# The down projections of an FFN's last two units, interleaved by token tile

## The chip, the core and the metric

The kernel runs on one core of a Trainium2 chip. The time is device microseconds of that core for one execution of the whole program. A core has a matrix engine (TensorE, PE in the rows), a vector engine (VectorE, DVE), a scalar engine (ScalarE, ACT), GpSimd (POOL) and a queue that only issues loads (SyncE, SP). Each runs its own instruction stream in order and they meet only at semaphores.

## The reference, cut to what matters

The program is one step of a four-layer network over 384 tokens (128 of a prompt, 256 of a sample), model width 1024. Every layer is a half-step FFN, a token mixer and another half-step FFN, so there are eight FFNs, f = 0 to 7. With the norm that comes ahead of it, one of them is

```python
def _half_ffn(x, m, j0, g, wg, wu, wd):
    h = _adanorm(x, g, m[:, :, j0], m[:, :, j0 + 1])
    f = (jax.nn.silu(h @ wg) * (h @ wu)) @ wd      # 1024 -> 2816 -> 1024
    return x + 0.5 * m[:, :, j0 + 2] * f
```

The mixers are a gated DeltaNet in layers 0 and 3, an attention in layer 1 and a pooling mixer in layer 2. So after f = 0 and 6 a DeltaNet input projection follows, after 2 the attention's, after 4 the pooling mixer's, after 1, 3 and 5 the next layer's first FFN, and after 7 only the final norm.

## The kernel before

**Units and parts.** The inner width 2816 is cut into 22 units of 128 channels. A unit's weights are three parts of 128x1024: part 0 is the gate's, part 1 the up projection's, part 2 the down projection's. SyncE loads them into `raw`, which has two slots that the units use in turn; `split_hi` and `split_lo` have the same two slots. ScalarE rounds a part to its high half (`round_part`, L729, `split_hi`) and VectorE subtracts to get the low half (`rest_part`, L1036, `split_lo`). The rounding of a part waits in `round_part` on the semaphore `part_done[q]`, until TensorE has finished with the part of the unit two before that has the same slot. A product is three matmuls, high by high and the two mixed ones (`three`, L1522).

**One unit.** TensorE makes gate (bank 6) and up (bank 7), 24 matmuls of 384 tokens each. Then ScalarE takes silu of the gate (L802), VectorE multiplies by up (L1118, `hidden`), ScalarE rounds that (L806, `hid_hi`) and VectorE makes the low half (L1120, `hid_lo`, which raises `hid_done`). While those run, TensorE makes the down projection of the unit before: three tiles of 128 tokens by two halves of 512 columns, three matmuls each, 18 in all, accumulated over all units in banks 0 to 5. So in `ffn` of TensorE the order is gate and up of unit k, down of unit k - 1, gate and up of unit k + 1; and at the end of an FFN gate and up of unit 21, down of unit 20, down of unit 21.

**The end of an FFN.** During the last down, TensorE raises `sub_done` behind tile 0 and behind tile 1 and `part_done[2]` behind tile 2. VectorE's `residual` waits for them tile by tile; for each tile it makes two products of bank and gate (L1146, `res_tmp`) and one of the two sums into `x` (L1149), while GpSimd makes the other (L598). Then comes the next norm: squares on ScalarE (L763), the root on GpSimd (L587, L588), scaling on VectorE (L1083), transposes on TensorE (L1546).

**The order on the other engines.** The next unit here is called the follower: the first unit of the phase that comes after the FFN. In the last body ScalarE's stream is: round parts 0 and 1 of the follower, silu, `hid_hi`, round part 2 of the follower. VectorE's is: rest of parts 0 and 1, `hidden`, `hid_lo`, rest of part 2, and only then `residual`. The follower takes the slot of unit 20, so part 2 of it waits for the down projection of unit 20:

```python
act.activation(hid_hi[:, par], hidden[:, par], ACT.Copy).then_inc(hid_hi_done, 1)
if nxt:
    round_part(nxt, 2)        # waits for part_done[2] of unit 20
...
dve.tensor_tensor(hid_lo[:, par], hidden[:, par], ...).then_inc(hid_done, 1)
if nxt:
    rest_part(nxt, 2)         # waits for the rounding above
```

Followers with fewer than three parts skip it: the pooling mixer's weights have two parts (f = 4), and f = 7 has no follower. In f = 0 alone, some steps of the next layers' modulation stand behind `rest_part(nxt, 2)`: products over `mod_raw` on VectorE (L376) and on GpSimd (L391), which ScalarE sums (L397).

Of the kernel before, what the change touches and what calls it, by code (L numbers as in the profile page):

```python
# [25 lines left out]
P = 128  # L26
# [5 lines left out]
NT = T // P  # L32
# [92 lines left out]
def build(nc, inp, out, stages=3 * DEPTH):  # L125
# [68 lines left out]
    def xT_base(r):  # L194
        return KT * (r - (r > 7))
# [5 lines left out]
    def place(name, shape, dtype=F32, at=None):  # L201
        size = int(np.prod(shape[1:])) * 4
        if at is None:
            at = top[0]
            top[0] += size + (-size) % 32
        assert at + size <= nc.sbuf_usable_end, (name, at + size, nc.sbuf_usable_end)
        return nc.alloc_sbuf_tensor_at(name, shape, dtype, offset=at)
# [28 lines left out]
    split_hi = place("split_hi", [P, 2, 3, PART], F32R)  # L236
    split_lo = place("split_lo", [P, 2, 3, PART], F32R)
# [9 lines left out]
    hid_hi = place("hid_hi", [P, 2, T], F32R, at=region_r + 42 * KB)  # L247
    hid_lo = place("hid_lo", [P, 2, T], F32R, at=region_r + 45 * KB)
# [35 lines left out]
    ps = [nc.alloc_psum_tensor(f"bank{i}", [P, 512], F32) for i in range(8)]  # L284
# [11 lines left out]
    hi_ready, lo_ready = sem("hi_ready"), sem("lo_ready")  # L296
    part_done = [sem(f"part_done{q}") for q in range(3)]
# [9 lines left out]
    sub_done, first_tap = sem("sub_done"), sem("first_tap")  # L307
    tr_ready, xn_ready, xT_ready = sem("tr_ready"), sem("xn_ready"), sem("xT_ready")
    silu_done, prod_done, hid_hi_done, hid_done = (sem(s) for s in ("silu_done", "prod_done", "hid_hi_done", "hid_done"))
# [94 lines left out]
    def bodies(eng, count, body):  # L404

        body(0, True, False)
        with eng.Fori(1, count - 1) as b:
            body(b, False, False)
        body(count - 1, False, True)
# [1106 lines left out]
    def _(pe):  # L1516
        def three(out, w_hi, w_lo, a_hi, a_lo, start, stop, weights_stationary=True):

            pairs = ((w_hi, a_hi), (w_hi, a_lo), (w_lo, a_hi))
            for i, (w, a) in enumerate(pairs if weights_stationary else ((w_hi, a_hi), (w_lo, a_hi), (w_hi, a_lo))):  # L1520
                lhsT, rhs = (w, a) if weights_stationary else (a, w)
                ins = pe.matmul(out, lhsT, rhs, start=start and i == 0, stop=stop and i == 2)  # L1522
            return ins
# [26 lines left out]
        def ffn(ph):  # L1550
            f = ph.index
            s0 = FT * f
            xb = xT_base(3 * (f // 2) + 2 * (f % 2))

            def down(unit, par, count, first, last):
                pe.wait_ge(hid_done, count)
                for t in range(NT):
                    for half in range(2):
                        c = slice(512 * half, 512 * half + 512)
                        tok = slice(t * P, (t + 1) * P)  # L1560
                        ins = three(ps[2 * t + half][:], split_hi[:, unit.slot, 2, c], split_lo[:, unit.slot, 2, c],
                                    hid_hi[:, par, tok], hid_lo[:, par, tok], first, last, weights_stationary=False)
                    if last and t < NT - 1:
                        ins.then_inc(sub_done, 1)
                ins.then_inc(part_done[2], 1)

            def body(b, first, last):
                for u in range(2):
                    k = u if first else ph.units - 2 + u if last else u
                    body_of = 0 if first or last else b  # L1570
                    unit = Unit(ph, k, body_of)
                    j = unit.local
                    if not (first and u == 0):
                        pe.wait_ge(silu_done, s0 + j)
                    for q, bank in ((0, BANK_GATE), (1, BANK_UP)):
                        pe.wait_ge(lo_ready, unit.split_count(q))
                        if q == 1 and not (first and u == 0 and f == 0):
                            pe.wait_ge(prod_done, s0 + j)
                        for kk in range(KT):
                            if first and u == 0 and q == 0:  # L1580
                                pe.wait_ge(xT_ready, xb + kk + 1)
                            w = slice(kk * P, (kk + 1) * P)
                            ins = three(ps[bank][:, 0:T], split_hi[:, unit.slot, q, w], split_lo[:, unit.slot, q, w],
                                        xT_hi[:, kk], xT_lo[:, kk], kk == 0, kk == KT - 1)
                        ins.then_inc(part_done[q], 1)
                    if first and u == 0:
                        continue
                    before = Unit(ph, k - 1, body_of)
                    pe.wait_ge(lo_ready, before.split_count(2))
                    down(before, (u - 1) % 2, s0 + j, first and u == 1, False)  # L1590
                    if last and u == 1:
                        down(unit, u, s0 + j + 1, False, True)

            bodies(pe, FT // 2, body)

        def proj_a(ph):
# [308 lines left out]
        for r in range(NORMS):  # L1905
            phs = by_stage[r]
            kind = phs[0].name[0]
            norm(r)
            if kind == "f":
                ffn(phs[0])  # L1910
            if kind == "a":
                proj_a(phs[0])
                delta_net(r // 3)
                tail(r // 3, phs[1], dn_o)
            if kind == "b":
                attention(phs[0])
                tail(r // 3, phs[1], at_o)
            if kind == "c":
                pooling(phs[0])
# [92 lines left out]
```

## Time and profile before

| | |
|---|---|
| three runs | 3816.53, 3821.39 and 3824.54 us, median 3821.39 |
| profiled execution | span 3821.7 us from the first to the last instruction, 54100 instructions |
| TensorE, matmuls | busy 3490.2 us, 91% |
| VectorE | busy 2808.5 us, 73% |
| ScalarE | busy 1598.7 us, 42% |
| GpSimd | busy 1245.6 us, 33% |
| mean granted TensorE clock | 0.964 |

No time is listed for the profiled execution apart from its span, which lies 0.3 us above the median of the runs. In the rows, a line is start and duration in us, engine, line of the kernel, operation, what is written and read, shapes and count; a bracket gives the idle time of the engine just before, and what ended it. Matmuls are pipelined, so what counts is the distance between their starts; their listed durations overlap.

### The profile page before, as it was taken

The numbers are of one execution on the slowest core, as the hardware profiler recorded it, in microseconds if no ns is written. First come the engines' busy times: TensorE is split into PE (matmuls) and PEld (weight loads), VectorE is DVE, ScalarE is ACT, GpSimd is POOL, SyncE is SP. The second block draws the span as 40 slices with busy tenths as digits, with TensorE's granted clock in tenths as the row PEclk, the third lists the DMA queues.
The fourth block names the chain that finished last, engine by engine and source line by source line (L and its number), as shares of the span: only waits on it lengthen the run. The fifth ranks groups of instructions, "written<-read, shape, count | busy, mean of one in ns | idle before, by whom it ended". The sixth has DMA issues, their size and how long they took to land.

```text
span 3821.7 us, 54100 instructions
## 1 busy us (share of the span) xinstructions
PE 3490.2 (91%) x19586; PEld 3226.6 (84%) x19586; DVE 2808.5 (73%) x3371; ACT 1598.7 (42%) x2650; POOL 1245.6 (33%) x683
## 2 busy tenths in 40 slices
PE   1999998997999999978999997899999998998998
PEld 0898888896998998957998996899899897886997
DVE  8889866776887787475886887788688776676333
ACT  3444552224444444354444443444444562224332
POOL 5445105552442342001441442344244004552000
PEclk9999999998999999989999998899999999998999
DMA  5455220002453454302553453255355230001332
GB/s 223 181 206 217 107 81 12 12 1 99 181 213 138 182 219 159 116 31 100 216 208 133 192 220 124 99 211 206 116 220 209 109 112 12 12 1 61 129 119 88
DMA packets 62833, 504.10 MB, mean 132 GB/s; under 512 B 6336, under 2 KB 14528, under 8 KB 16496
## 3 DMA queue, kind: packets, MB, share of 16 engines
q1 hardware_dynamic: 60432, 493.12, 33.2%
q0 software_dynamic: 2272, 9.22, 0.7%
q8 instruction: 86, 1.41, 0.1%
q14 instruction: 43, 0.35, 0.0%
HBM read 497.60 MB, written 4.72 MB: 131 GB/s over the span
## 4 chain that ended last, share of the span: by engine, by line
PE 80%; DVE 10%; POOL 3%; issue 2%; ACT 2%; DMA 0%; DVEq 0%; POOLq 0%; ACTq 0%
PE bank L1522 67%; PE bank L1684 9%; PE bank L1682 2%; DVE xT_lo L1095 1%; DVE res_tmp L1146 1%; POOL rstd L588 1%; DVE xT_hi L1094 1%; POOL rstd L587 1%; DVE mod_junk L376 1%; DVE split_lo L1036 1%; POOL work L647 1%; PE bank L1633 1%; DVE work L1296 0%; DVE at_small L1412 0%; POOL x L598 0%
## 5 line engine op out<-in xcount | busy, mean ns | idle before, releaser
L1522 PE MATMUL bank<-xT_hi,split_hi 128*128 128x384 f32 (+1 forms) x3344 | 1144.1, 342 | 29.1 <-DVE xT_lo L1095 26.4
L1522 PE MATMUL bank<-xT_lo,split_hi 128*128 128x384 f32 (+1 forms) x3344 | 1135.0, 339 | 0.0
L1522 PE MATMUL bank<-xT_hi,split_lo 128*128 128x384 f32 (+1 forms) x3344 | 1134.6, 339 | 0.0
L391 POOL TENSOR_TENSOR mod_prod<-mod_raw,cond 128x1024 f32<-128x1024 f32 x266 | 764.5, 2894 | 1090.4 <-ACT mod_prod L397 1021.3
L1036 DVE TENSOR_TENSOR split_lo<-raw,split_hi 128x1024 fp32r<-128x1024 f32 x644 | 768.5, 1222 | 286.2 <-ACT split_hi L729 286.2
L376 DVE SCALAR_TENSOR_TENSOR mod_junk<-mod_raw,cond 128x1024 f32<-128x1024 f32 x270 | 838.9, 3107 | 22.3 <-DVE mod_junk L376 21.5
L729 ACT ACTIVATE split_hi<-raw 128x1024 fp32r<-128x1024 f32 x644 | 653.7, 1051 | 400.7 <-DMA raw<-ffn_w 232.7
L1522 PEld LDWEIGHTS bank<-xT_hi,split_hi 128*128 128x128 f32 (+1 forms) x3344 | 631.0, 189 | 48.1 <-DVE xT_lo L1095 36.3
L1522 PEld LDWEIGHTS bank<-xT_lo,split_hi 128*128 128x128 f32 (+1 forms) x3344 | 630.9, 189 | 8.8 <-issue 0.4
L1522 PEld LDWEIGHTS bank<-xT_hi,split_lo 128*128 128x128 f32 (+1 forms) x3344 | 630.4, 189 | 1.1
L1522 PE MATMUL bank<-split_hi,hid_hi 128*128 128x512 f32 x1056 | 411.7, 390 | 7.7 <-DVE hid_lo L1120 7.7
L806 ACT ACTIVATE hid_hi<-hidden 128x384 fp32r<-128x384 f32 x176 | 92.4, 525 | 772.0 <-DVE hidden L1118 772.0
L1522 PE MATMUL bank<-split_lo,hid_hi 128*128 128x512 f32 x1056 | 411.4, 390 | 0.0
L1522 PE MATMUL bank<-split_hi,hid_lo 128*128 128x512 f32 x1056 | 411.3, 389 | 0.0
L1684 PE MATMUL bank<-work,work 128*128 128x128 f32 x2688 | 353.1, 283 | 32.9 <-DVE work L1296 27.9
L1684 PEld LDWEIGHTS bank<-work,work 128*128 128x128 f32 x2688 | 331.4, 195 | 42.0 <-issue 34.8
L397 ACT ACTIVATE mod_prod<-mod_prod 128x1024 f32<-128x1024 f32 x276 | 287.8, 1044 | 42.1 <-POOL mod_prod L391 42.1
L598 POOL TENSOR_TENSOR x<-x,res_tmp 128x512 f32<-128x512 f32 x36 | 45.9, 1274 | 674.9 <-DVE res_tmp L1146 674.9
L915 ACT ACTIVATE work<-bank 128x512 f32<-128x512 f32 x168 | 100.3, 597 | 372.8 <-PE bank L1682 372.8
L1522 PEld LDWEIGHTS bank<-split_hi,hid_hi 128*128 128x128 f32 x1056 | 198.5, 188 | 42.9 <-DVE hid_lo L1120 8.1
L1522 PEld LDWEIGHTS bank<-split_hi,hid_lo 128*128 128x128 f32 x1056 | 198.5, 188 | 41.4
L677 POOL TENSOR_TENSOR work<-work,level_mask 128x512 f32<-128x512 f32 x168 | 215.7, 1304 | 48.1 <-PE bank L1684 36.8
(208 smaller groups left out, 3735.2 us busy)
## 6 DMA issues: line engine op xcount, KB each, us to landing
raw<-ffn_w SPq DMA_DIRECT2D x176, 1536.0 KB, 7.6
mod_raw<-mod_w SPq DMA_DIRECT2D x134, 1024.0 KB, 4.8
raw<-a_in_w SPq DMA_DIRECT2D x20, 1536.0 KB, 6.4
raw<-b_in_w SPq DMA_DIRECT2D x8, 1536.0 KB, 6.5
mod_first<-mod_w SPq DMA_DIRECT2D x10, 1024.0 KB, 22.9
raw<-a_out_w SPq DMA_DIRECT2D x4, 1536.0 KB, 6.2
raw<-b_out_w SPq DMA_DIRECT2D x2, 1536.0 KB, 6.2
raw<-a_in_w SPq DMA_DIRECT2D x2, 1152.0 KB, 5.3
```

The lines of the kernel that those rows point to most:

```text
L376: eng.scalar_tensor_tensor(mod_junk[:], weights[:, t], 1.0, cond[:, c], ALU.mult, ALU.mult, accum_out=mod_column(layer, unit, t, c)).then_ ...
L391: eng.tensor_tensor(buf, weights[:, t], cond[:, 1], ALU.mult).then_inc(mod_count("mult", m, 1)[0], 1)
L397: eng.activation(buf, buf, ACT.Copy, accum_out=mod_column(layer, unit, t, 1)).then_inc(mod_count("act", m, 1)[0], 1)
L598: pool.tensor_tensor(x[:, t, 0:512], x[:, t, 0:512], res_tmp[:, 2 * t % 3], ALU.add).then_inc(res_pool, 1)
L677: pool.tensor_tensor(w[W_MASK + lev % 2][:], w[W_A][:], per_head(level_mask[:, d, lev]), ALU.mult).then_inc(dn_pool[d], 2 if from_nothing( ...
L729: act.activation(split_hi[:, unit.slot, q, 0:w], raw[:, unit.slot, q, 0:w], ACT.Copy).then_inc(hi_ready, 1)
L806: act.activation(hid_hi[:, par], hidden[:, par], ACT.Copy).then_inc(hid_hi_done, 1)
L915: act.activation(work[d][W_U][:].rearrange("p h c -> p (h c)"), ps[4 * d + 2][:], ACT.Copy).then_inc(dn_act[d], 1)
L1036: dve.tensor_tensor(split_lo[:, unit.slot, q, 0:w], raw[:, unit.slot, q, 0:w], f32(split_hi[:, unit.slot, q, 0:w]), ALU.subtract).then_inc ...
L1522: ins = pe.matmul(out, lhsT, rhs, start=start and i == 0, stop=stop and i == 2)
L1682: ins = pe.transpose(dst, lhsT(h), ident[:])
L1684: ins = pe.matmul(dst, lhsT(h), rhs(h), start=True, stop=True)
```

## The change

The last body of an FFN no longer makes the down projection of unit 20 and then that of unit 21. It waits until the hidden values of unit 21 are there, and then makes, for each token tile and column half, three matmuls of unit 20 and three of unit 21. `sub_done` is raised after 12 and after 24 of the 36 matmuls, where it was raised after 24 and after 30. `part_done[2]` of unit 20, raised after matmul 18 before, is raised by the last three matmuls of unit 20, which end with matmul 33. The other bodies and the other engines are not edited.

```diff
+            def down_part(unit, par, t, half, first, last):
+                c = slice(512 * half, 512 * half + 512)
+                tok = slice(t * P, (t + 1) * P)
+                return three(ps[2 * t + half][:], split_hi[:, unit.slot, 2, c], split_lo[:, unit.slot, 2, c],
+                             hid_hi[:, par, tok], hid_lo[:, par, tok], first, last, weights_stationary=False)
+
             def down(unit, par, count, first, last):
                 pe.wait_ge(hid_done, count)
                 for t in range(NT):
                     for half in range(2):
-                        ...
-                    if last and t < NT - 1:
-                        ins.then_inc(sub_done, 1)
+                        ins = down_part(unit, par, t, half, first, last)
                 ins.then_inc(part_done[2], 1)
+
+            def down_last_two(before, unit, count):
+
+                pe.wait_ge(lo_ready, unit.split_count(2))
+                pe.wait_ge(hid_done, count)
+                for t in range(NT):
+                    for half in range(2):
+                        one = down_part(before, 0, t, half, False, False)
+                        two = down_part(unit, 1, t, half, False, True)
+                    if t < NT - 1:
+                        two.then_inc(sub_done, 1)
+                one.then_inc(part_done[2], 1)
+                two.then_inc(part_done[2], 1)
...
                     before = Unit(ph, k - 1, body_of)
+                    if last and u == 1:
+                        down_last_two(before, unit, s0 + j + 1)
+                        continue
                     pe.wait_ge(lo_ready, before.split_count(2))
                     down(before, (u - 1) % 2, s0 + j, first and u == 1, False)
-                    if last and u == 1:
-                        down(unit, u, s0 + j + 1, False, True)
```

## Rows read from the trace of the kernel before

**Rows 1.** The page: TensorE's share, the chain that ended last, a group of matmuls.

```profile
PE 3490.2 (91%) x19586; PEld 3226.6 (84%) x19586; DVE 2808.5 (73%) x3371; ACT 1598.7 (42%) x2650; POOL 1245.6 (33%) x683
...
PE 80%; DVE 10%; POOL 3%; issue 2%; ACT 2%; DMA 0%; DVEq 0%; POOLq 0%; ACTq 0%
...
L1522 PE MATMUL bank<-split_hi,hid_hi 128*128 128x512 f32 x1056 | 411.7, 390 | 7.7 <-DVE hid_lo L1120 7.7
```

**Rows 2.** Timeline of TensorE at the end of FFN 1: matmuls 1, 18 and 36.

```profile
1201.92 0.39 PE L1522 MATMUL bank<-split_hi,hid_hi 128*128 128x512 f32 x1
...
1205.78 0.39 PE L1522 MATMUL bank<-split_hi,hid_lo 128*128 128x512 f32 x1
...
1209.86 0.39 PE L1522 MATMUL bank<-split_hi,hid_lo 128*128 128x512 f32 x1
```

**Rows 3.** Timeline of VectorE at the end of FFN 1.

```profile
1203.27 0.56 DVE L1120 TENSOR_TENSOR hid_lo<-hidden,hid_hi 128x384 fp32r<-128x384 f32 x1 [0.59 <-ACT hid_hi L806]
1207.30 1.23 DVE L1036 TENSOR_TENSOR split_lo<-raw,split_hi 128x1024 fp32r<-128x1024 f32 x1 [3.47 <-ACT split_hi L729]
1208.44 1.28 DVE L1146 TENSOR_TENSOR res_tmp<-bank,gate_bc 128x512 f32<-128x512 f32 x2
...
1213.46 1.27 DVE L1146 TENSOR_TENSOR res_tmp<-bank,gate_bc 128x512 f32<-128x512 f32 x2
```

**Rows 4.** Timeline of ScalarE at the end of FFN 1.

```profile
1206.20 1.06 ACT L729 ACTIVATE split_hi<-raw 128x1024 fp32r<-128x1024 f32 x1 [2.96 <-PE bank L1522]
```

**Rows 5.** Timeline of all engines at the end of FFN 0.

```profile
379.82 1.04 ACT L729 ACTIVATE split_hi<-raw 128x1024 fp32r<-128x1024 f32 x1
379.94 1.57 DVE L1120 TENSOR_TENSOR hid_lo<-hidden,hid_hi 128x384 fp32r<-128x384 f32 x1 [0.59 <-ACT hid_hi L806]
...
381.44 1.21 DVE L1036 TENSOR_TENSOR split_lo<-raw,split_hi 128x1024 fp32r<-128x1024 f32 x1
381.57 0.29 PEld L1522 LDWEIGHTS bank<-split_hi,hid_hi 128*128 128x128 f32 x1 [8.15 <-DVE hid_lo L1120]
381.57 0.80 PE L1522 MATMUL bank<-split_hi,hid_hi 128*128 128x512 f32 x1 [7.73 <-DVE hid_lo L1120]
...
382.04 6.16 POOL L391 TENSOR_TENSOR mod_prod<-mod_raw,cond 128x1024 f32<-128x1024 f32 x2 [0.94 <-ACT mod_prod L397]
...
382.58 3.39 DVE L376 SCALAR_TENSOR_TENSOR mod_junk<-mod_raw,cond 128x1024 f32<-128x1024 f32 x1
...
384.71 0.39 PE L1522 MATMUL bank<-split_lo,hid_hi 128*128 128x512 f32 x1
...
387.00 0.39 PE L1522 MATMUL bank<-split_hi,hid_lo 128*128 128x512 f32 x1
...
389.39 1.23 DVE L376 SCALAR_TENSOR_TENSOR mod_junk<-mod_raw,cond 128x1024 f32<-128x1024 f32 x1
...
391.81 1.28 DVE L1146 TENSOR_TENSOR res_tmp<-bank,gate_bc 128x512 f32<-128x512 f32 x2
```

**Rows 6.** Timeline of TensorE at the end of FFN 7: matmuls 1 and 24.

```profile
3795.12 0.39 PE L1522 MATMUL bank<-split_hi,hid_hi 128*128 128x512 f32 x1
...
3800.33 0.39 PE L1522 MATMUL bank<-split_hi,hid_lo 128*128 128x512 f32 x1
```

**Rows 7.** Timeline of VectorE at the end of FFN 7.

```profile
3796.47 0.56 DVE L1120 TENSOR_TENSOR hid_lo<-hidden,hid_hi 128x384 fp32r<-128x384 f32 x1 [0.59 <-ACT hid_hi L806]
3800.83 1.29 DVE L1146 TENSOR_TENSOR res_tmp<-bank,gate_bc 128x512 f32<-128x512 f32 x2 [3.81 <-PE bank L1522]
...
3805.86 1.27 DVE L1146 TENSOR_TENSOR res_tmp<-bank,gate_bc 128x512 f32<-128x512 f32 x2
```

**Rows 8.** Windows: busy time, instructions, granted clock, DMA share, GB/s after FFN 0's wait.

```profile
381.50:384.70 3.20, 3.13 (x7) 2.49 (x8) 3.20 (x3) 1.44 (x4) 2.66 (x1) 0.50 0.49 142
```

**Rows 9.** Timeline of TensorE in the DeltaNet, after two equal gaps.

```profile
632.29 1.13 PE L1684 MATMUL bank<-work,work 128*128 128x128 f32 x8 [2.37 <-DVE work L1296]
...
726.16 2.05 PE L1684 MATMUL bank<-work,work 128*128 128x128 f32 x8 [2.37 <-DVE work L1296]
```

More of the change, by code:

```diff
@@ L1558, in down @@
                     for half in range(2):
[L1559 to L1562, printed above, removed]
-                    if last and t < NT - 1:
-                        ins.then_inc(sub_done, 1)
-                ins.then_inc(part_done[2], 1)
+                        ins = down_part(unit, par, t, half, first, last)
+                ins.then_inc(part_done[2], 1)
+            def down_last_two(before, unit, count):
[9 more added lines that the diff above has]
+                two.then_inc(part_done[2], 1)
             def body(b, first, last):
```

## The prediction

> **What bounds the kernel now.** I read the page first. TensorE is busy 91% of the span, and 80% of the chain that ended last is its own; VectorE has 10%, DMA 0% [rows 1]. So the time is set by TensorE's stream and by the places where it stops for VectorE. The change touches one such place, the end of each of the eight FFNs, so I read the timelines there, engine by engine, and asked at each what ends last.
>
> At the end of FFN 1 TensorE doesn't stop: 36 down matmuls start between 1201.92 and 1209.86, 7.94 us in 35 steps, 0.227 us a step [rows 2]. Under the first 18 of them runs the work that the last 18 need: `hidden`, `hid_hi` and `hid_lo`, until 1203.27 + 0.56 = 1203.83 [rows 3]. That is the cover that the old order gives. Over the whole run TensorE waited only once for `hid_lo` ahead of a down projection, 7.7 us [rows 1], in FFN 0 [rows 5].
>
> What the reader is to see next is on VectorE. Its residual starts at 1208.44, straight behind `split_lo`, the low half of the follower's part 2, which starts at 1207.30 after a wait for ScalarE [rows 3]. ScalarE's `split_hi` starts at 1206.20, released by TensorE [rows 4]: 0.42 us behind the start of matmul 18 at 1205.78, the last of unit 20. So the residual is not set by `sub_done` but by the release of unit 20's slot: TensorE, ScalarE, VectorE, residual. FFNs 1, 2, 3, 5 and 6 have this pattern, each with `split_hi` 4.28 us behind the first down matmul. FFN 0 has it with the modulation steps behind. FFNs 4 and 7 have no part 2 to prepare, and there the residual follows matmul 24 by 0.50 us [rows 6, 7].
>
> From the start of the residual on the time is a series on VectorE (2.51 us for each tile, 1208.44 to 1213.46 for two [rows 3]) and then the norm; TensorE is done at about 1210.3 and waits. What moves the start of the residual moves all that follows.
>
> **The change, part by part.** (1) The wait for `hid_done` now stands ahead of all 36 matmuls. The `hidden` chain itself is not edited. It ends at 1203.83, and in FFN 0 a matmul starts 0.06 us behind the end of `hid_lo` (381.51 to 381.57 [rows 5]). So the first down matmul starts at 1203.89 where it started at 1201.92: 1.97 us of bare wait. The weights for the first matmul then load with nothing beside them: between 0 and 0.29 us, the length of that load in FFN 0 [rows 5]; I take 0.1, since matmuls and loads of later pairs overlap. Together 2.07 us. The number of matmuls and their sizes stay, and the new wait for `lo_ready` comes earlier in VectorE's order than `hid_lo`, so it costs nothing.
>
> That weight load and its matmul both start at 381.57 and both end their idle time on `hid_lo` [rows 5], so the load was not moved ahead of the wait. The Trainium skill ("TensorE: Matmul & The Clock Gate", Architectural detail: the array is 16× 32×32, not 1× 128×128) says that TensorE can pull a weight load ahead of matmuls in flight; were that so here too, the 0.1 would be nil and the sum 0.7 us smaller.
>
> (2) The release of unit 20's slot moves from matmul 18 to matmul 33. That one starts at 1203.89 + 0.1 + 32 x 0.227 = 1211.25, and `split_hi` 0.42 behind it at 1211.67 instead of 1206.20: 5.47 us later. Queued behind it on ScalarE is only the norm; queued behind `split_lo` on VectorE is the whole residual. From there the steps are as before: 1.10 us to `split_lo`, 1.14 us more to the residual, so that starts at 1213.9. The last matmul starts at 1211.9 and is done by then, so all three tiles are ready, the residual runs without a pause, and everything behind it is 5.47 us late. Five FFNs: 27.3 us.
>
> The same page and section call the queues of ScalarE and VectorE strictly first in, first out. By that rule no residual can pass a waiting `split_lo`; it speaks against the change, and the 3.47 us that VectorE sat idle ahead of `split_lo` [rows 3] agree. A queue that let the residual pass would give rival (b).
>
> (3) FFN 0. Here `hid_lo` ends late for its own reasons and TensorE waits already; it starts at 381.57 as before. Its first 7 steps took 3.14 us, and matmul 18 starts at 387.00 [rows 5]. `split_hi` of part 2 started at 379.82, since unit 20 had long been done. Now it follows matmul 33: 387.00 + 15 x 0.227 + 0.42 = 390.82, 11.0 us later. Behind it stand `split_lo`, four modulation products on VectorE and, through ScalarE's sums, two on GpSimd; all move with it. `split_lo` itself had waited for `hid_lo`, not for ScalarE, and can gain up to 0.6 us of that. A product next to GpSimd's took 3.39 us, one alone 1.23 [rows 5]. If none met GpSimd, four would take about 5.1 in place of 9.2 us, 4.1 less; if a third one met it, 2.1 more. So between 11.0 - 0.6 - 4.1 = 6.3 and 13.1; I take 11.0, because both sides move by about the same and meet again.
>
> (4) FFNs 4 and 7. The first matmul moves from 3795.12 to 3796.47 + 0.56 + 0.06 = 3797.09, and 0.1 for the load. Tile 0 is ready at 3797.19 + 11 x 0.227 + 0.50 = 3800.19, tile 1 at 3802.91, tile 2 at 3797.19 + 35 x 0.227 + 0.50 = 3805.64. VectorE, at 2.51 us a tile, is free each time 0.2 us before. So the third tile starts at 3805.64 where it started at 3805.86 [rows 7]: 0.2 us earlier in each, 0.5 in both. This is all that the earlier `sub_done` buys where nothing stands in front of it.
>
> **The sum.** 27.3 + 11.0 - 0.5 = 37.8 us. On the span of 3821.7 that is 3859.5; the median of the runs shown is 0.3 lower, so 3859.2 us, or 1.0% slower.
>
> **The rivals.** (a) The clock falls in the new gap. In FFN 0, after its long wait, the first 7 steps took 3.14 us, against 7 x 0.227 = 1.59: 1.55 us lost, at a granted clock of 0.50 (1.2 GHz) after 7.7 us without a matmul [rows 5, 8]. The new gap is shorter, 1.9 us. In the DeltaNet two equal gaps of 2.37 us ended differently, one with eight matmuls in 1.13 us, the other in 2.05 [rows 9]; of ten such gaps there, eight were followed by 1.13 us. Ahead of our gap TensorE is busier than there, so I take no loss for the forecast. If all seven lost it: 7 x 1.55 = 10.9 more, 3870 us.
>
> (b) Not slower: the residual doesn't stay behind `split_lo`, because unit 20's slot is released early. Then tile 0 of FFN 1 starts at 1203.99 + 11 x 0.227 + 0.50 = 1206.99 and tile 2 at 1212.43 instead of 1213.46, 1.0 us gained in each of five, 0.5 in FFNs 4 and 7, and nothing in FFN 0, whose modulation steps end at 391.81 anyway. About 5.6 us gained: 3816 us, which is 0.15% and within 0.2%, about what a measurement of this kernel can tell from no change. It decides when `split_hi` starts before 1206.99 - 2.24 = 1204.75, within 0.9 us of the first matmul. For it speaks only that the release is a count that I read from the code; against it, that the order in the code puts matmul 33 there.
>
> (c) The delay is partly taken up later. If the phase behind an FFN waited for a load or for GpSimd and not for the norm, a later residual would cost less. For it: a mixer's first weights come with a new kind of load behind FFNs 0, 2 and 6. Against it: DMA has 0% of the chain [rows 1]. If it took up all of these three: 37.8 - 11.0 - 2 x 5.47 = 15.9 us, 3837 us.
>
> **How the numbers follow.** Forecast 0.73, (a) 0.14, (c) 0.08, (b) 0.05. The low end: no weight load to wait for (0.7 less) and FFN 0 at 6.3 (4.7 less) give 3853.8; the three runs scatter by some 3 to 5 us, so 3851. The high end: (a) with FFN 0 at 13.1, 3872. This leaves out (b) and (c), 13 in 100. Slower by over 0.2%: forecast, (a) and (c), 0.95. Within 0.2%: most of (b), 0.04. Faster: 0.01.
>
> **What the profile of the changed kernel would show.** TensorE with a gap of about 1.9 us ahead of the down matmuls of FFNs 1 to 7, ended by `hid_lo`, eight such waits in all where there was one. `split_hi` of part 2 about 0.4 us behind matmul 33 of 36, some 7.8 us behind the first, where it was 4.28. Residuals of FFNs 1, 2, 3, 5 and 6 straight behind `split_lo`, with the last down matmul already done. In FFN 0 some 10 us of idle VectorE between `hid_lo` and `split_lo`. In FFN 7 res_tmp in three pairs 2.7 us apart. I am wrong if a residual starts ahead of `split_lo`, if `split_hi` starts while many down matmuls are still to come, or if the phases behind the FFNs take less time than before.

## The result, and the profile after

The changed kernel takes 3868.89 us (median of four runs, 3866.68 to 3872.29) against 3820.51 us (four runs) before: ratio 1.0125, interval 1.0111 to 1.0139, 48.4 us slower. The forecast was 3859, the range 3851 to 3872. The profiled execution has a span of 3865.2 us.

TensorE's waits in the changed kernel; the columns are total us, times and the longest one:

```profile
PE bank L1532 <- DVE res_tmp L1146: 28.5, 15, 11.4
...
PE bank L1522 <- DVE hid_lo L1120: 25.1, 8, 11.9
```

Before, `hid_lo` held TensorE once, for 7.7 us [rows 1]; now it does so at the end of all eight FFNs. TensorE's first matmuls behind the FFN, which take the banks over, wait more for `res_tmp`, too: 28.5 us in 15 waits, where it was 8.0 us in 5.

The end of FFN 1 after the change, ScalarE, then VectorE:

```profile
1212.82 0.52 ACT L806 ACTIVATE hid_hi<-hidden 128x384 fp32r<-128x384 f32 x1 [4.34 <-DVE hidden L1118]
1223.45 1.06 ACT L729 ACTIVATE split_hi<-raw 128x1024 fp32r<-128x1024 f32 x1 [10.11 <-PE bank L1522]
```
```profile
1213.37 0.56 DVE L1120 TENSOR_TENSOR hid_lo<-hidden,hid_hi 128x384 fp32r<-128x384 f32 x1 [0.59 <-ACT hid_hi L806]
1224.55 1.23 DVE L1036 TENSOR_TENSOR split_lo<-raw,split_hi 128x1024 fp32r<-128x1024 f32 x1 [10.61 <-ACT split_hi L729]
1225.69 1.28 DVE L1146 TENSOR_TENSOR res_tmp<-bank,gate_bc 128x512 f32<-128x512 f32 x2
...
1230.69 1.27 DVE L1146 TENSOR_TENSOR res_tmp<-bank,gate_bc 128x512 f32<-128x512 f32 x2
```

The order is that of [rows 3, 4]: the residual starts as soon as `split_lo` ends, and `split_lo` as soon as `split_hi` does. Only the release comes later. VectorE now sits idle for 10.61 us ahead of `split_lo`, where it was 3.47 us. Tile 0 is complete with matmul 12, which starts at 1218.26 in the rows below, 6.3 us ahead of `split_lo`. From `hid_lo` to the third tile of the residual it is 1230.69 - 1213.37 = 17.32 us, against 1213.46 - 1203.27 = 10.19 before: 7.13 us later, not 5.47.

TensorE in the same place shows the other 1.66 us:

```profile
1211.85 0.34 PE L1522 MATMUL bank<-xT_hi,split_lo 128*128 128x384 f32 x1
1214.08 0.47 PE L1522 MATMUL bank<-split_hi,hid_hi 128*128 128x512 f32 x1 [1.89 <-DVE hid_lo L1120]
1214.39 0.39 PE L1522 MATMUL bank<-split_lo,hid_hi 128*128 128x512 f32 x1
1214.62 0.52 PE L1522 MATMUL bank<-split_hi,hid_lo 128*128 128x512 f32 x1
1214.93 0.63 PE L1522 MATMUL bank<-split_hi,hid_hi 128*128 128x512 f32 x1
1215.36 0.63 PE L1522 MATMUL bank<-split_lo,hid_hi 128*128 128x512 f32 x1
...
1218.26 0.40 PE L1522 MATMUL bank<-split_hi,hid_lo 128*128 128x512 f32 x1
1218.50 0.39 PE L1522 MATMUL bank<-split_hi,hid_hi 128*128 128x512 f32 x1
...
1223.03 0.39 PE L1522 MATMUL bank<-split_hi,hid_lo 128*128 128x512 f32 x1
```

The gap is 1.89 us. Behind it the first step from start to start is 0.31 us (the first weight load) and the second 0.23, the old rate; then the steps grow to 0.43 us for seven matmuls: the clock fell to its half, behind the gap and not in it. The last row is matmul 33, which releases unit 20's slot, and `split_hi` starts 0.42 us behind its start. The windows of 4.3 us from the first down matmul of FFNs 1 to 7 (the number before the last two columns is the granted clock):

```profile
1214.00:1218.30 4.30, 4.22 (x12) 3.37 (x13) 0.00 (x0) 0.00 (x0) 0.00 (x0) 0.60 0.00 0
1518.10:1522.40 4.30, 4.25 (x12) 3.41 (x13) 0.00 (x0) 0.00 (x0) 0.00 (x0) 0.60 0.00 0
2061.80:2066.10 4.30, 4.25 (x19) 3.56 (x20) 0.00 (x0) 0.00 (x0) 0.00 (x0) 1.00 0.02 4
2364.10:2368.40 4.30, 4.29 (x12) 3.38 (x13) 0.00 (x0) 0.00 (x0) 0.00 (x0) 0.61 0.26 109
2715.70:2720.00 4.30, 4.30 (x12) 3.41 (x13) 0.00 (x0) 0.00 (x0) 0.00 (x0) 0.61 0.00 0
3019.80:3024.10 4.30, 4.21 (x12) 3.35 (x13) 0.00 (x0) 0.00 (x0) 0.00 (x0) 0.60 0.00 0
3838.60:3842.90 4.30, 4.28 (x12) 3.43 (x13) 0.00 (x0) 0.00 (x0) 0.00 (x0) 0.62 0.02 4
```

In six of seven it is 0.60 to 0.62, a stretch that is mostly at 1.2 GHz and starts and ends at 2.4; these windows hold 12 matmuls. FFN 3 kept 1.00, with 19. FFN 3 is also the one whose residual came 5.53 us later than before.

The third tile of the residual, counted from the start of `hid_lo`, in us, before and after:

| FFN | 0 | 1 | 2 | 3 | 4 | 5 | 6 | 7 |
|---|---|---|---|---|---|---|---|---|
| before | 16.87 | 10.19 | 10.18 | 10.19 | 9.39 | 10.19 | 10.19 | 9.39 |
| after | 28.44 | 17.32 | 17.35 | 15.72 | 10.97 | 17.33 | 17.31 | 10.95 |
| later by | 11.57 | 7.13 | 7.17 | 5.53 | 1.58 | 7.14 | 7.12 | 1.56 |

The sum of the last row is 48.8 us, next to 48.4 between the medians. The two spans differ by 43.5 only, and the changed kernel's profiled run, 3867.0 us, lies 1.9 us below its median. The missing 5 us lie where nothing was edited: FFN 0 is over 2.2 us sooner, the attention took 235.3 us between two residuals (238.2 before), the pooling mixer 48.6 (50.3). Such stretches vary from one profile to the next in all kernels below, the attention's from 235.3 to 239.0, and not with the lateness of the residual ahead: e8, whose residuals are 2.7 us sooner than before, has 235.3 as well.

### The profile page after: what moved, and what is told of

The parts are those of the page before. It is cut to its first block, busy times and chain, and to the rows that moved or that the text cites. A ratio compares the mean times of both kernels' runs of the same rounds, so it can differ in the third digit from the quotient of the medians.

```text
span 3865.2 us, 54100 instructions
## 1 busy us (share of the span) xinstructions
PE 3496.0 (90%) x19586; PEld 3227.5 (84%) x19586; DVE 2809.9 (73%) x3371; ACT 1598.9 (41%) x2650; POOL 1245.2 (32%) x683
## 3 DMA queue, kind: packets, MB, share of 16 engines
q8 instruction: 86, 1.41, 0.2%
## 4 chain that ended last, share of the span: by engine, by line
PE 81%; DVE 10%; POOL 3%; issue 2%; ACT 2%; DMA 0%; DVEq 0%; POOLq 0%; ACTq 0%
PE bank L1522 68%; PE bank L1699 9%; PE bank L1697 2%; DVE xT_lo L1095 1%; POOL rstd L588 1%; DVE res_tmp L1146 1%; DVE xT_hi L1094 1%; POOL rstd L587 1%; DVE mod_junk L376 1%; DVE split_lo L1036 1%; POOL work L647 1%; PE bank L1648 1%; DVE work L1296 0%; DVE at_small L1412 0%; ACT split_hi L729 0%
## 5 line engine op out<-in xcount | busy, mean ns | idle before, releaser
L677 POOL TENSOR_TENSOR work<-work,level_mask 128x512 f32<-128x512 f32 x168 | 215.8, 1304 | 48.4 <-PE bank L1699 37.1
```

The source lines that it names most:

```text
L677: pool.tensor_tensor(w[W_MASK + lev % 2][:], w[W_A][:], per_head(level_mask[:, d, lev]), ALU.mult).then_inc(dn_pool[d], 2 if from_nothing( ...
```

## The experiments

Theory A was that of the prediction, with the clock as the part to be settled. The runs take the change apart, fill its gap, and take the queue on VectorE away.

**The late release alone** (e1). The old order, with the release of unit 20 raised by matmul 33. `held` is set for the down projection of unit 20 in the last body, and the lines that pass it are not shown.

```diff
+                        if last and t == NT - 1 and half == 0:
+                            ins.then_inc(part_done[2], 1)
                     if last and t < NT - 1:
                         ins.then_inc(sub_done, 1)
-                ins.then_inc(part_done[2], 1)
+                if not held:
+                    ins.then_inc(part_done[2], 1)
```

> The old order (unit 20, then unit 21, no new wait), with one part of the change alone: the semaphore that frees unit 20's slot is raised by matmul 33 of 36 and not by matmul 18. Theory A (the residual is queued on VectorE behind the low half of the follower's part 2, and that waits for the release): residual of FFNs 1, 2, 3, 5 and 6 later by 15 x 0.227 = 3.4 us, FFN 0 later by 6.9 us, FFNs 4 and 7 unmoved, TensorE without a gap; in all 24 us, about 3844 us. Rival B (only the wait for the hidden values and the clock behind it cost time, the release is hidden under the residual): no change, 3820 us.

Measured 3849.23 us, ratio 1.0071 (1.0054 to 1.0088). In FFN 1 on VectorE:

```profile
1211.51 0.56 DVE L1120 TENSOR_TENSOR hid_lo<-hidden,hid_hi 128x384 fp32r<-128x384 f32 x1 [0.59 <-ACT hid_hi L806]
1218.93 1.23 DVE L1036 TENSOR_TENSOR split_lo<-raw,split_hi 128x1024 fp32r<-128x1024 f32 x1 [6.87 <-ACT split_hi L729]
1220.07 1.28 DVE L1146 TENSOR_TENSOR res_tmp<-bank,gate_bc 128x512 f32<-128x512 f32 x2
```

From `hid_lo` to the residual 8.56 us where it was 5.17: 3.4 us later, as expected, in all five; FFN 0 is 6.1 us later (6.9 expected), FFNs 4 and 7 not at all. That makes 23 us; the median is 27 us up (interval 21 to 34). TensorE does the same matmuls in the same order without a gap, so a semaphore raised 15 matmuls later costs this by itself. Rival B falls.

**The wait alone** (e2). The old order and the old release, the wait for `hid_done` of unit 21 ahead of both downs.

```diff
+                    if last and u == 1:
+                        pe.wait_ge(hid_done, s0 + j + 1)
                     down(before, (u - 1) % 2, s0 + j, first and u == 1, False)
```

> The old order and the old release behind matmul 18, with the other part of the change alone: the wait for the hidden values of unit 21 stands ahead of all 36 down matmuls. Theory A: the gap (1.97 + 0.1 us) and the loss at the lower clock behind it (1.6 us where it comes) move the residual by about 3.7 us in each of FFNs 1 to 7, and FFN 0 by 7.6 us, 33 us in all, about 3854 us. Rival B (wait and clock are the whole of it): the same as the changed kernel, about 3869 us. If the clock does not fall: 22 us, 3843 us.

Measured 3854.87 us, ratio 1.0087 (1.0070 to 1.0104), as theory A has it, and 14 us below the changed kernel, so the wait is not the whole. The third tile came 2.14, 2.13 and 2.14 us later in FFNs 1, 3 and 7 and 3.70 to 3.75 us in FFNs 2, 4, 5 and 6: a bare wait of 2.1 us (1.97 + 0.1 in the prediction), and 1.6 more where the clock fell. The FFN ends add up to 29.5 us and the median rose by 33 (interval 27 to 40), so the time alone would not tell the four falls from the seven that were expected. The two parts overlap in FFN 0 (6.1 and 8.2 alone, 11.6 together) and don't add up there.

**The queue taken away** (e3). The changed kernel, with the low half of the follower's part 2 behind the residual in FFNs 1 to 6.

```diff
-                    if nxt:
+                    if nxt and not (last and u == 1 and f):
                         rest_part(nxt, 2)
...
             residual(r, Unit(phs[-1], phs[-1].units - 1))
+            if kind == "f" and phs[0].index:
+                nxt = following(Unit(phs[0], phs[0].units - 1))
+                if nxt:
+                    rest_part(nxt, 2)
```

> The changed kernel, but in FFNs 1 to 6 the low half of the follower's part 2 is made behind the residual on VectorE, not ahead of it. Theory A: the residual no longer waits for the release; its third tile starts about 11.0 us behind hid_lo where it was 10.2 before the change, so 0.8 us late in four or five FFNs, 1.6 us in FFNs 4 and 7, and FFN 0, which keeps its order, 11.6 us late: 18 us in all, about 3839 us. Rival B: no gain against the changed kernel, about 3869 us. Rival C (interleaving two units in one bank slows the matmuls or VectorE's reads of the banks): well over 3839 us, with res_tmp or the matmuls longer than before.

Measured 3837.45 us, ratio 1.0041 (1.0027 to 1.0055): 31 us less than the changed kernel by an edit of VectorE's order alone. VectorE in FFN 1:

```profile
1216.03 0.56 DVE L1120 TENSOR_TENSOR hid_lo<-hidden,hid_hi 128x384 fp32r<-128x384 f32 x1 [0.59 <-ACT hid_hi L806]
1219.83 1.29 DVE L1146 TENSOR_TENSOR res_tmp<-bank,gate_bc 128x512 f32<-128x512 f32 x2 [3.24 <-PE bank L1526]
...
1225.36 1.29 DVE L1146 TENSOR_TENSOR res_tmp<-bank,gate_bc 128x512 f32<-128x512 f32 x2 [0.26 <-PE bank L1526]
```

The third tile was at 9.33 us (FFNs 1, 3, 6, clock kept) and at 10.90 to 10.95 (FFNs 2, 4, 5, 7, clock fallen). Neither rival holds: 3.80 us from `hid_lo` to the residual in FFN 1 is what 12 matmuls at full rate give, so sharing a bank between two units costs nothing that the rows show.

**The gap filled** (e5). Eight matmuls into the gate's bank, whose result nothing reads.

```diff
+                if f:
+                    pe.wait_ge(hid_done, count - 1)
+                    pe.wait_ge(silu_done, count)
+                    for i in range(8):
+                        pe.matmul(ps[BANK_GATE][:], hid_hi[:, 0, 0:P], split_hi[:, before.slot, 2, 0:512], start=True, stop=True)
                 pe.wait_ge(hid_done, count)
```

> The changed kernel with eight extra matmuls of 512 columns in FFNs 1 to 7, between the up projection and the wait for the hidden values, into the gate's bank, which nothing reads any more; 8 x 0.227 = 1.8 us, less than the gap, so they delay nothing by themselves. Theory A with the clock as the missing part: the gap shrinks to about 0.2 us, the granted clock stays at 1.00, each residual comes 5.5 us later than before and not 7.15, 1.6 us gained in six FFNs, about 3859 us. Rival C (not the gap but the interleaving slows the first down matmuls): no change, 3869 us.

Measured 3861.25 us, ratio 1.0102 (1.0085 to 1.0119). Windows of the fill and of the 36 down matmuls in FFN 1:

```profile
1213.70:1215.50 1.80, 1.80 (x9) 1.22 (x7) 1.10 (x2) 0.53 (x1) 0.00 (x0) 1.00 0.00 0
1215.60:1224.00 8.40, 8.40 (x36) 6.64 (x36) 0.00 (x0) 0.61 (x1) 0.00 (x0) 1.00 0.00 0
```

The clock stays at 1.00. The third tile is 5.46 to 5.50 us later in FFNs 1, 2, 3, 5 and 6, 0.1 us sooner in FFNs 4 and 7, 11.4 us later in FFN 0: 38.6 us, where the prediction's sum without the clock was 37.8. The median is 7.6 us below the changed kernel's; the two intervals just overlap, so it is the FFN ends and the clock that decide. The rival, that the interleaving slows the matmuls, falls.

**Cover kept, queue as before** (e7). Nine matmuls of unit 20 run first, so the wait costs nothing; the rest is interleaved, in FFNs 1 to 7. In `ORDER` each entry is unit (0 for unit 20, 1 for 21), tile and half, three matmuls each.

```diff
+    ORDER = ((0, 0, 0), (0, 0, 1), (0, 1, 0), (1, 0, 0), (1, 0, 1), (0, 1, 1),
+             (1, 1, 0), (1, 1, 1), (0, 2, 0), (0, 2, 1), (1, 2, 0), (1, 2, 1))
...
+                for i, (which, t, half) in enumerate(ORDER):
+                    if i == 3:
+                        pe.wait_ge(lo_ready, unit.split_count(2))
+                        pe.wait_ge(hid_done, count)
...
```

> The order with nine matmuls of cover in FFNs 1 to 7, but the low half of the follower's part 2 ahead of the residual as before. Theory A: the release comes with matmul 30, 29 x 0.227 + 0.42 = 7.0 us behind the first, so the residual starts at 9.2 us where it was 6.5: 5 x 2.7 = 13.6 us lost, 4 us gained in FFNs 4 and 7: about 3830 us, without any gap or fall of the clock. Rival B (no gap, no loss): 3816 us or less.

Measured 3830.38 us, ratio 1.0025 (1.0014 to 1.0035), as expected: an order without a gap that finishes tile 0 sooner is still slower, because unit 20 ends later (third tile 2.8 us later in five FFNs, 1.9 sooner in two).

**The queue alone** (e6) and **both** (e4). e6 is the kernel before with e3's edit, e4 is e7 with it.

> The kernel before, and only the low half of the follower's part 2 moved behind the residual in FFNs 1 to 6. Theory A: the residual starts with tile 0, at matmul 24 + 0.50 = 5.7 us behind the first down matmul and not at 6.5: 5 x 0.8 = 4 us gained, about 3816 us. Rival B: no change.

> From the kernel before, in FFNs 1 to 7: nine matmuls of unit 20 first (tile 0 and half of tile 1), as cover for the hidden values of unit 21; then tile 0 of unit 21, the rest of tile 1 of both, tile 2 of both; and the low half of the follower's part 2 behind the residual. FFN 0 stays as before. Theory A: tile 0 is ready 14 x 0.227 + 0.50 = 3.7 us behind the first down matmul, VectorE then sets the pace at 2.51 us a tile, the third tile starts at 8.7 us where it was 11.5 (10.7 in FFNs 4 and 7): 5 x 2.8 + 2 x 2.0 = 18 us gained, about 3802 us. Rival B: nothing to gain at the release, at most 3816 us.

Measured 3823.79 us (e6; ratio 1.0005, 0.9996 to 1.0015) and 3810.70 us (e4; 0.9970, 0.9961 to 0.9979). The FFN ends did what was expected: the third tile 0.78 us sooner in e6, 2.7 and 1.9 sooner in e4. But e6 gained nothing, and e4 10.5 us instead of 18. From the third tile of the residual to the third xhat (the scaled tile of the next norm) it took 7.08 to 7.10 us in each of the five, where it was 6.25. GpSimd in FFN 1 of e6 shows why:

```profile
1217.35 0.51 POOL L587 TENSOR_SCALAR rstd<-sumsq 128x1 f32<-128x1 f32 x1
1217.95 1.41 POOL L588 TENSOR_TENSOR rstd<-rstd,neg_half 128x1 f32<-128x1 f32 x1
1219.44 0.75 POOL L587 TENSOR_SCALAR rstd<-sumsq 128x1 f32<-128x1 f32 x1
1220.28 0.55 POOL L588 TENSOR_TENSOR rstd<-rstd,neg_half 128x1 f32<-128x1 f32 x1
```

The first root took 1.41 us, the next 0.55: it ran beside VectorE's `split_lo` (1217.74 to 1218.95). GpSimd's three roots are a series, so the third xhat came 0.83 us late. That is all that e6 had won, and 4 of the 7.5 us that e4 lacks; where the others went is not shown.

**The low half in the norm** (e9 alone, e8 with the cover). `rest_part` moves out of the last body, as in e3, and to behind the third xhat, where VectorE idled 1.57 us and GpSimd's roots are done.

```diff
+            if r and by_stage[r - 1][0].name == "ffn" and by_stage[r - 1][0].index:
+                ended = by_stage[r - 1][0]
+                rest_part(following(Unit(ended, ended.units - 1)), 2)
             for k in range(KT):
```

> The kernel before with that move of the low half alone. Theory A: the residual starts 0.8 us sooner in FFNs 1, 2, 3, 5 and 6, the root stays at 0.57 us, 4 us gained, about 3817 us. Rival: given back as in the version with it straight behind the residual, 3821 us or more.

> The order with nine matmuls of cover in FFNs 1 to 7, and the low half of the follower's part 2 not straight behind the residual but in the norm, behind the third xhat, where VectorE idles 1.6 us before the first xT_hi. Theory A, with the loss found behind the residual put down to that subtraction next to GpSimd's root (1.41 us in place of 0.57, the third xhat 0.75 us late in five FFNs): the root stays at 0.57 us, the residuals end as early as with the low half straight behind them, 2.7 us early in five FFNs and 1.9 in two, and nothing is given back: 17 us gained, about 3804 us. Rival (the loss has another cause, as a load that goes out later): no better than that version, about 3811 us.

Measured 3802.79 us (e9; ratio 0.9944, 0.9930 to 0.9957) and 3785.50 us (e8; 0.9904, 0.9888 to 0.9919): 14 and 18 us better than expected, so theory A was not all. The FFN ends fit (third tile at 9.40 and 7.51 us); the surplus lies mainly ahead of FFNs 2, 4 and 6, where the stretch from the residual to the `hid_lo` of the next FFN's last unit fell from 286.3 to 286.7 us to 281.2 to 281.4. Before, VectorE and GpSimd in the norm ahead of FFN 2:

```profile
1223.77 0.35 DVE L1094 CAST xT_hi<-scratch 128x384 fp32r<-128x384 f32 x1
1224.16 0.56 DVE L1095 TENSOR_TENSOR xT_lo<-scratch,xT_hi 128x384 fp32r<-128x384 f32 x1
1224.63 2.53 DVE L1094 CAST xT_hi<-scratch 128x384 fp32r<-128x384 f32 x1
1227.20 2.58 DVE L1095 TENSOR_TENSOR xT_lo<-scratch,xT_hi 128x384 fp32r<-128x384 f32 x1
```
```profile
1224.56 4.80 POOL L391 TENSOR_TENSOR mod_prod<-mod_raw,cond 128x1024 f32<-128x1024 f32 x2 [4.88 <-PE bank L1546]
```

and GpSimd in e9:

```profile
1231.52 4.94 POOL L391 TENSOR_TENSOR mod_prod<-mod_raw,cond 128x1024 f32<-128x1024 f32 x2 [11.31 <-DMA mod_raw<-mod_w]
```

SyncE's loads, before and in e9:

```profile
1208.70 0.34 SPq L500 DMA_DIRECT2D raw<-ffn_w  x1
1209.41 0.34 SPq L506 DMA_DIRECT2D mod_raw<-mod_w  x1
```
```profile
1222.31 0.34 SPq L500 DMA_DIRECT2D raw<-ffn_w  x1
1223.03 0.34 SPq L506 DMA_DIRECT2D mod_raw<-mod_w  x1
```

Before, two of VectorE's steps took 2.5 us where their like take 0.35 and 0.56, beside GpSimd's modulation product. In e9 that product waits for its load: the load of the unit two behind the follower, which needs the follower's low halves, and the modulation load queued behind it on SyncE go out 12.3 us later, counted from the last `hid_lo`, and the collision is gone. In e6 they went out later, too, but by 7.9 us, and the product still met two such steps. The edit had not aimed at that, so e10 tested it alone and e11 together with the rest (theory D).

**GpSimd made to wait** (e10: the kernel before; e11: e8), in FFNs 1 to 6.

```diff
             pool.wait_ge(tr_ready, KT * (3 * (f // 2) + 2 * (f % 2)) + KT)
+            if f:
+                pool.wait_ge(xT_ready, xT_base(3 * (f // 2) + 2 * (f % 2)) + KT)
```

> The kernel before, with one wait more: in FFNs 1 to 6 GpSimd begins the first modulation product only when VectorE has made the last xT_lo of the norm. Theory D (the gain that the low half in the norm brought beyond the residual is that the modulation load goes out 14 us later, so that GpSimd's product no longer runs beside VectorE's xT_hi and xT_lo): no xT_hi or xT_lo of 2.5 us in place of 0.36 and 0.56, 4.2 to 4.9 us gained in each of six FFNs, about 27 us, 3795 us, with FFN ends as before. Rival (the gain comes from the order of the loads themselves): no change, 3821 us.

> All that helped together: nine matmuls of cover, the low half of the follower's part 2 in the norm, and GpSimd's wait. Theory D: FFNs 2, 4 and 6 have that gain already, FFNs 1, 3 and 5 add 4.2 to 4.9 us each: about 13 us below the version without the wait, 3772 us. Rival: 3785 us.

Measured 3789.67 us (e10; ratio 0.9916, 0.9900 to 0.9933) and 3777.47 us (e11; 0.9880, 0.9864 to 0.9897). The norm ahead of FFN 2 in e10, VectorE, then GpSimd:

```profile
1220.06 0.35 DVE L1096 CAST xT_hi<-scratch 128x384 fp32r<-128x384 f32 x1
1220.44 0.56 DVE L1097 TENSOR_TENSOR xT_lo<-scratch,xT_hi 128x384 fp32r<-128x384 f32 x1
1220.92 4.56 DVE L1038 TENSOR_TENSOR split_lo<-raw,split_hi 128x1024 fp32r<-128x1024 f32 x2
```
```profile
1221.43 6.31 POOL L391 TENSOR_TENSOR mod_prod<-mod_raw,cond 128x1024 f32<-128x1024 f32 x2 [9.79 <-DVE xT_lo L1097]
```

In each of the six norms ahead of FFNs 1 to 6 one `xT_hi` and one `xT_lo` took 2.5 to 2.6 us before; in e10 none does. With FFN ends as before (third tile at 10.20 us), the six stretches from a residual to the next in which these norms lie are 4.4 to 5.3 us shorter each, 29.8 us in all, and the one ahead of FFN 7, which has no such wait, is the same: theory D holds, at a little more than the 27 us expected. The rest of the 35 us between the medians lies, in the profile, where nothing was edited. The product now meets two `split_lo`, which take 4.56 us where they took 2.35, but there TensorE does not wait for them.

e11 is the best version, 47 us below the kernel before, and 91 below the changed one. It gained 8 us on e8 and not 13: ahead of FFNs 1, 3 and 5 it has the 4.6, 4.8 and 5.5 us, but the first DeltaNet, attention and pooling stretches were 1.9, 2.1 and 1.8 us longer in that profile; whether by chance is not shown.

## Why the prediction was right, and where it was off

**Right in the mechanism.** The step that decided, part 2 of the change, is shown three times: the late release alone costs 3.4 us in each of five FFNs (e1); with the low half out of VectorE's way, 31 of 48 us go (e3); with cover and without a gap, the late release still makes the kernel slower (e7). Rival (b), not slower, fails: `split_hi` starts at 1223.45, 0.42 us behind matmul 33. Rival (c), that a later phase takes the delay up, fails: the sum over the FFN ends is 48.8 us and the time rose by 48.4. The attention and the pooling mixer were shorter in the profile, which the prediction had named as a sign of being wrong; but they are as short in kernels whose residuals came sooner than before, so the delay is not what shortened them.

One row does not carry what the prediction put on it. It took the 3.47 us that VectorE sat idle ahead of `split_lo` [rows 3] as agreeing that no residual passes a waiting `split_lo`. But matmul 24, the last of tile 0, started at about 1207.14, and a residual follows it by 0.50 us [rows 6, 7]: at about 1207.6 `split_lo` had already started, and no residual had been ready to pass it. The rows that show it are those after the change: tile 0 complete at about 1218.8, VectorE idle until 1224.55.

**Right in the sizes, but for one.** The bare wait was to be 2.07 us and was 2.13 to 2.14 where the clock held (e2). The first weight load added 0.08 us (starts 1214.08 and 1214.39, 0.31 us apart instead of 0.227) where 0.1 was taken. Five FFNs at 5.47 us: 5.53 in the one that kept its clock, 5.46 to 5.50 with the gap filled. FFN 0 at 11.0: 11.57; 13 matmuls ran at the lower clock behind its longer wait where 7 had, which put `split_hi` 1.4 us later than worked out. Of that, 0.5 us came back because `split_lo` no longer waited for `hid_lo`, as the lower bound had it, and 0.3 in the modulation products behind it. FFNs 4 and 7 at -0.2: -0.1 with the gap filled.

**The step that failed** is "so I take no loss for the forecast" in rival (a). The two gaps of the DeltaNet [rows 9] gave the right question and the wrong answer: eight of eleven gaps of 2.36 to 2.37 us in that trace kept the clock (the prediction counted ten), but in the three kernels that have our gap of 1.8 to 1.9 us unfilled (the changed one, e2, e3) it fell behind 14 of 21, six of seven in the changed one. The price is 1.6 us each, about the 1.55 taken from FFN 0: 9.6 of the 11.0 us by which the FFN ends exceed the sum of 37.8; 0.6 more is FFN 0's. So rival (a) is what happened, at six falls and not seven. The measured 3869 lies in the range only because its high end was worked out from that rival. That TensorE was busier ahead of the gap was no protection. With eight unneeded matmuls in the gap all seven kept it (e5), so the gap is the cause. Why the clock held in one FFN and not in the next is open; the same FFN kept it in one kernel and lost it in another (FFN 1 kept it in e2 and e3 and lost it in the changed kernel).

**Not seen at all** was that the place was worth more than the change. The prediction took [rows 3] as a chain that only the release could move; that `split_lo` could stand elsewhere, and that the norm behind it has GpSimd's product in it, was worth more than any order of the down matmuls: one wait on GpSimd gained 35 us (e10), the best order of the matmuls, with the queue cleared as well, 10.5 (e4).

## What to carry to other kernels

Before matmuls are reordered, list every semaphore that the moved ones raise: the one the change is about (`sub_done`) came 12 and 6 matmuls earlier, the one it passed over (`part_done[2]`) 15 later, and what stood first in VectorE's queue waited for the second. Leave the producer's chain its cover (nine matmuls were enough here) and clear the consumer's queue first; only then does interleaving gain. When a result beats its theory, as e8 did, look for what moved with it: here it was a load, and following it up gave 35 us by one wait.

## What the runs showed of the hardware

A gap of 1.84 to 1.89 us in a dense stream of matmuls was followed, in 14 of 21 cases, by a fall of the granted clock to 0.50 (1.2 GHz) that began only when the stream had resumed, and cost 1.6 us. With eight unneeded matmuls in the gap it did not come in any of seven cases.

GpSimd and VectorE held one another up: a root of 128x1 took 1.41 us in place of 0.55 beside `split_lo`, and VectorE's 0.35 and 0.56 us steps took 2.5 beside a product of GpSimd. The Trainium skill ("SBUF — State Buffer", SBUF: two separate sides) says that the two engines share a pair of ports as an exclusive lock: when a VectorE instruction in a two-port mode, or with two SBUF inputs beside a GpSimd one that reads SBUF, meets a GpSimd instruction, the second to start is blocked until the first has ended. These rows agree: 2.5 us is about one of GpSimd's two products (4.80 us for both), and the slow root ended 0.41 us after `split_lo` did.
